# An encoder trunk: unused products in five waits of TensorE, an early table load, an earlier first weight and one square moved

### What does this kernel compute?

```python
for layer in range(2):
    h = h + 0.5 * swiglu(rms_norm(h, norm_ffn1[layer]), gate1, up1, down1)   # inner width 2816
    hn = rms_norm(h, norm_mix[layer])
    # layer 0: windowed attention beside a pooling mixer, one output projection
    # layer 1: Re(2-D DFT over positions and the 256 channels of a group), one output projection
    h = h + mixer(hn)
    h = h + 0.5 * swiglu(rms_norm(h, norm_ffn2[layer]), gate2, up2, down2)
return rms_norm(h, norm_final)[:, 16:]
```

### What was edited?

Before the first tile of h, ScalarE runs one copy of eight columns into a new buffer that nothing reads. The first weights' load is issued behind h's first tile and the second behind the fourth (both stood behind the second), and both engines prepare these weights after tiles one and five instead of two and six. TensorE multiplies ones by ones at five places, with results that nothing reads. For the last tile of the odd layer's norm the square and its addition come ahead of the tile's high and low parts.

```diff
+WARM_UP, WARM_SQUARES, WARM_NORM, WARM_RESULTS = 20, 16, 36, 16
...
+    def last_square(i, m):
+
+        return i == NORMS.index("mix_1") and m == KD - 1
...
@@ SyncE
-            if n == 1:
-                load(0)
-                load(1)
+            if n in (0, 3):
+                load(n // 3)
...
@@ ScalarE, norm_tile (VectorE's is changed alike, with add_square and plain_lo)
+                if last_square(i, m):
+                    squares(i, m, m)
                 if i != norm_of("final"):
                     plain_hi(i, m)
-                squares(i, m, m)
+                if not last_square(i, m):
+                    squares(i, m, m)
...
@@ ScalarE, start (VectorE's loop is changed alike)
+        act.wait_ge(setup_done, 2)
+        A.activation(unused[:, :], minus_half[:, :], ACT.Copy)
         act.wait_ge(gain_in, 16)
         for n, m in enumerate(TILES[0]):
             act.wait_ge(h_in[m], 16)
             norm_tile(0, m)
-            if n in (1, 5):
+            if n in (0, 4):
                 weights_to(n // 4 - 4)
...
@@ TensorE
+        def warm(n, bank, at=0):
+            for _ in range(n):
+                M.matmul(banks[:, bank, at:at + P], ones[:, :], ones[:, :], start=True, stop=True)
...
+                warm(WARM_SQUARES, 3)
                 end_statistics(1)
+                warm(WARM_SQUARES, 0)
                 end_broadcast(1)
...
                 plain_unit(0, u)
+                if u == 3 and not early:
+                    warm(WARM_SQUARES, 7)
                 if u == (1 if early else 3):
                     statistics(i)
...
         pe.wait_ge(setup_done, 2)
-        for n in range(WARM_UP):
-            M.matmul(banks[:, 7, 0:P], ones[:, :], ones[:, :], start=True, stop=True)
+        warm(WARM_UP, 7)
         ffn(0, norm_of("ffn1_0"))
...
                 for i, (t0, rows, s) in enumerate(FT_TILES):
+                    if cd == len(FIRST_CD):
+                        pe.wait_ge(var_done, norm_of("mix_1") + 1)
+                        warm(WARM_NORM, STAT)
                     if cd >= len(FIRST_CD):
                         pe.wait_ge(cd_done, cd - 3)
...
+        warm(WARM_RESULTS, 0)
         pe.wait_ge(pd_done, pd)
```

More of the change, by code:

```diff
@@ L292 @@
 EARLY = (1, 2)
-WARM_UP = 20
+WARM_UP, WARM_SQUARES, WARM_NORM, WARM_RESULTS = 20, 16, 36, 16
 SUMS = ("T1", "T2", "T3", "N4")
@@ L394, in build @@
     rstd_tok = sb("rstd_tok", [P, KD])
+    unused = sb("unused", [P, KD])
     WL, XF, AC = NS * QUARTER, 7 * KP * TH, 7 * 2 * TH
@@ L1371, in norm_tile @@
             else:
+                if last_square(i, m):
+                    add_square(i, m)
                 if i != norm_of("final"):
                     plain_lo(i, m)
-                add_square(i, m)
+                if not last_square(i, m):
+                    add_square(i, m)
         def late_squares(f, n0, n1):
```

### What does the profiler show before the change?

One profiled execution on the slowest core, in us unless ns is written; L12 is line 12 of the kernel. 1 busy time (PEld: TensorE's weight loads), 2 busy tenths in 40 slices (PEclk: granted clock), 3 DMA queues, 4 the chain that ended last, 5 costly groups with the idle time before them and its releaser, 6 DMA issues.

```text
span 2479.8 us, 37500 instructions
## 1 busy us (share of the span) xinstructions
PE 2400.6 (97%) x13364; PEld 2332.4 (94%) x13364; DVE 1783.9 (72%) x3332; ACT 1272.2 (51%) x2424; POOL 394.7 (16%) x450
## 2 busy tenths in 40 slices
PE   8999999999899999999999999999999999999998
PEld 8999999999579999999999999999989999999997
DVE  7877877653745867867657886886655887787766
ACT  7555555531644555554545455455543655455553
POOL 1111111106001111111101111111112211111110
PEclk9999999999999999999999999999999999999999
DMA  5455555522014455555534555555421455555553
GB/s 160 108 114 125 118 115 123 116 89 73 18 26 94 101 118 121 108 119 121 122 98 81 125 111 119 119 119 119 105 73 43 122 111 119 121 119 121 126 116 121
DMA packets 144761, 265.19 MB, mean 107 GB/s; under 512 B 16448, under 2 KB 29120, under 8 KB 144448
## 3 DMA queue, kind: packets, MB, share of 16 engines
q1 hardware_dynamic: 92160, 167.34, 24.0%
q0 software_dynamic: 52416, 95.44, 23.3%
HBM read 259.44 MB, written 3.28 MB: 106 GB/s over the span
## 4 chain that ended last, share of the span: by engine, by line
PE 75%; DVE 13%; issue 6%; ACT 5%; DMA 0%; POOL 0%; DVEq 0%; SPq 0%; ACTq 0%; POOLq 0%
PE banks L2055 13%; PE banks L2056 13%; PE banks L2057 13%; PE banks L1969 13%; PE banks L2074 5%; PE banks L2128 5%; PE banks L2130 4%; PE banks L2129 4%; PE banks L1962 3%; DVE act_lo L1496 2%; DVE w_lo L1265 2%; ACT w_hi L850 2%; DVE h L1521 2%; DVE act L1485 1%; DVE w_sum L1257 1%
## 5 line engine op out<-in xcount | busy, mean ns | idle before, releaser
L2055 PE MATMUL banks<-xf_hi,w_hi 128*128 128x400 f32 (+2 forms) x2240 | 767.0, 342 | 11.9 <-ACT p L1051 11.4
L2056 PE MATMUL banks<-xf_lo,w_hi 128*128 128x400 f32 (+2 forms) x2240 | 768.3, 343 | 0.0
L2057 PE MATMUL banks<-xf_hi,w_lo 128*128 128x400 f32 (+2 forms) x2240 | 766.1, 342 | 0.0
L737 POOL DMA_DIRECT2D w_lo<-gate_up_dram x268 | 232.1, 871 | 1378.2 <-ACT w_lo L849 1377.7
L2055 PEld LDWEIGHTS banks<-xf_hi,w_hi 128*128 128x128 f32 x2240 | 421.0, 188 | 17.6 <-DVE w_lo L1265 16.2
L2057 PEld LDWEIGHTS banks<-xf_hi,w_lo 128*128 128x128 f32 x2240 | 423.4, 189 | 0.0
L2056 PEld LDWEIGHTS banks<-xf_lo,w_hi 128*128 128x128 f32 x2240 | 421.5, 188 | 0.0
L850 ACT ACTIVATE w_hi<-w_sum 128x512 fp32r<-128x512 f32 x464 | 285.4, 625 | 201.2 <-DVE w_sum L1249 77.2
L849 ACT ACTIVATE w_lo<-raw 128x512 fp32r<-128x512 f32 x364 | 227.7, 625 | 215.0 <-PE banks L2057 119.5
L1265 DVE TENSOR_TENSOR w_lo<-w_sum,w_hi 128x512 fp32r<-128x512 f32 x464 | 319.7, 689 | 21.5 <-ACT w_hi L850 21.4
L2128 PE MATMUL banks<-act_hi,w_hi 128*128 128x400 f32 (+2 forms) x896 | 311.4, 347 | 23.4 <-DVE act_lo L1496 11.7
(11 more groups left out here) (222 smaller groups left out, 3562.5 us busy)
## 6 DMA issues: line engine op xcount, KB each, us to landing
raw<-gate_up_dram SPq DMA_DIRECT2D x352, 256.0 KB, 4.1
w_lo<-gate_up_dram POOLq DMA_DIRECT2D x268, 256.0 KB, 5.9
raw<-down_dram SPq DMA_DIRECT2D x128, 256.0 KB, 4.6
w_lo<-down_dram POOLq DMA_DIRECT2D x96, 256.0 KB, 6.6
raw<-down_rest_dram SPq DMA_DIRECT2D x80, 192.0 KB, 2.4
raw<-w_in_dram SPq DMA_DIRECT2D x20, 256.0 KB, 3.2
raw<-w_fourier_dram SPq DMA_DIRECT2D x8, 576.0 KB, 3.8
raw<-w_out_dram SPq DMA_DIRECT2D x16, 256.0 KB, 3.3
```

The lines of the kernel that those rows point to most:

```text
L737: pool.dma_start(w_lo[:, n % NS, 0:u.cols], source(LOADS[u.of[u.kind]].what), accum_op=ALU.add).then_inc(low_made[n % NS], 16)
L2055: M.matmul(out, a_hi, b_hi, start=fresh and k == 0, stop=False, skip_group_check=True)
L2056: M.matmul(out, a_hi, b_lo, start=False, stop=False, skip_group_check=True)
L2057: ins = M.matmul(out, a_lo, b_hi, start=False, stop=k == KP - 1, skip_group_check=True)
```

### How fast was the old version?

| | |
|---|---|
| time, median of 3 runs | 2482.33 us (2481.13 to 2485.15) |
| profiled execution, its time and its span | 2481.65 us, 2479.8 us |
| TensorE busy | 2400.6 us (97%) |
| VectorE, ScalarE, GpSimd busy | 1783.9 us (72%), 1272.2 us (51%), 394.7 us (16%) |
| chain of waits | TensorE 75%, VectorE 13%, issue 6%, ScalarE 5% |
| granted clock over the span | 0.992 |
| granted clock from 1849 to 1854 us | 0.50 |
| DMA from 11 to 14.8 us | 407 GB/s |
| ScalarE's first table load, from 4.55 us on | 1.28 us |

### What did the forecast say?

TensorE, busy 97% of the span with 75% of the chain of waits, was taken as the bound. Terms of -0.5, 3.5, 1.1, 0.2 and 2.9 made 7.2 us, shaded to 6.2: 2488.5 us, between 2484 and 2493.5.

### Faster or slower?

Change in run time: +0.39%.

The changed kernel took 2490.93 us, the median of six runs (2486.33 to 2493.26); the kernel before took 2482.44 us beside it. The ratio of the runs is 1.0039, with a 95% interval of 1.0028 to 1.0049 (the medians by themselves give 1.0034): the change made the kernel slower by 0.3 to 0.4%.

The account below looks back on a forecast made before the run.

Parts of the forecast that it names:

- The price of a product: One unused product, two passes over 128 columns of float32, costs 0.22 to 0.24 us; 16 take about 3.5, 36 about 7.9.
- The last lead: Last feed-forward's lead: statistics follow 72 products with no wait, so 16 unused products are added whole, a 3.5 us loss.
- The end: Before the last squares and broadcast: products delay the broadcast by 3.7 us, full clock returns 0.8, a 2.9 us loss.
- The odd layer: 36 products in TensorE's 3.81 us pause lose 1.1 us; those before the results lose 0.2 us.
- the 36 products in the layer's pause: Odd layer: products end near 1852.7, 3.5 us behind the old restart; with 2.4 of slow clock regained, 1.1 us lost.
- the 16 before its results: Odd layer, before the results: products fill a wait and delay work that VectorE paces, a 0.2 us loss.
- the 2.4 us of lower clock: Odd layer after the pause: TensorE runs at 0.50 of its clock for 5.5 us, which costs 2.4 us.
- The start: Before the first statistics: weights come earlier, later tiles of h no sooner, products stand before the statistics; gain 0.5 us.
- The early table load: At the start ScalarE loses 1.28 us of table load before h and waits 1.36 us for h's third tile.
- The sum: Whole kernel: -0.5 + 3.5 + 1.1 + 0.2 + 2.9 = 7.2 us slower, shaded to 6.2.

### Why was the prediction right, and which terms were too small?

The main cause of the measured outcome is the unused products: they take longer than the waits they were put into. With all of them left out and the rest of the change kept, the kernel took 2482.5 us, a ratio of 1.0000 (0.9991 to 1.0009) to the kernel before; with the products alone put into the kernel before it took 2493.06 us, a ratio of 1.0041 (1.0028 to 1.0053), beside 1.0039 for the whole change.

*The price of a product.* It was put at 0.22 to 0.24 us, from a broadcast of two passes over its columns; the trace shows 3.57 us for 16, 0.223 us each, in two records of 111.6 ns. The Trainium skill, page "TensorE: Matmul & The Clock Gate", section "Wait — 56ns, not 53.3ns?", gives 55.6 ns for a product of 128 columns at the upper clock, and the Trainium skill, page "FP8 and Floating Point Precision", section "TensorE Precision Notes", counts four passes for true float32. Four times 55.6 would be 222 ns, an estimate from these two pages of the Trainium skill, and the trace agrees. No run tried a product of fewer passes, or smaller groups.

*The last lead.* In the lead of the last feed-forward (its first blocks of weights) the prediction saw the statistics, TensorE's sums of the squares, follow at once, so that 16 products cost their whole 3.5 us. They cost 3.57 us in the trace, and with them alone left out the kernel took 2486.17 us, 4.8 less.

*The end.* Predicted were 2.9 us: 3.7 of delay less 0.8 for a broadcast at the upper clock. From the last product of the feed-forward to VectorE's scaling the changed kernel took 9.38 us, and 6.60 us without these products: 2.78. The time without them was 2486.71 us, 4.2 less.

*The odd layer.* These are the terms that were mis-sized: 1.1 us for the 36 products in the layer's pause and 0.2 for the 16 before its results, 1.3 together; the layer is 2.5 us longer in the trace. In the pause TensorE waits for a bank that VectorE empties with the norm's factor; it stood for 3.81 us and then ran at the lower clock. The prediction took the 2.4 us of lower clock as wholly regained. The restart comes 3.75 us later than before (1852.91 against 1849.16 us) and the first product with the tables 2.46 later, so only 1.3 came back. The rest stands for the most part in a second wait, 0.94 us, for a bank that VectorE empties behind a part of the tables, and that part stands behind the tile which the products delay. In the kernel before TensorE ran slowly enough to meet no such wait. With these 36 products alone left out the kernel took 2487.63 us, 3.3 less. The 16 before the results stand in a wait of 1.93 us and take about 3.6; the prediction held that they mostly delay work that VectorE paces. From the layer's statistics to the end of the last lead's first blocks it takes 119.26 us without any product of the change and 120.82 with these 16 alone in the layer: some 1.6 us, from one trace of each.

*The start.* Predicted was a gain of 0.5 us, since the later tiles of h cannot land sooner; the statistics started 0.25 us earlier. VectorE's last sum ended 0.70 us earlier, and the products stood 0.5 us beyond it. What the prediction did not see is that the clock can fall there: without the products TensorE waited 2.96 us, and the granted clock then averaged 0.72 from 33 to 39 us, where it is 1.00 with them; the broadcast started 1.75 us later. So the start is the one place where the traces show a group that earned something, measured against a kernel whose clock fell there; in the profiled execution of the kernel before it did not fall. This may be part of why the single removals (4.8, 4.2 and 3.3 us) add up to 12.3 us, more than the 8.4 of all together. The rest is not explained; the intervals of these ratios are 2 us or more to either side.

*The early table load.* It takes 1.28 us at 0.74 us instead of 4.55, and buys little, since ScalarE then waits for h. The Trainium skill, page "ScalarE: Activation LUTs", section "What ACT_TABLE_LOAD costs", gives about 1283 ns for the load and about 1380 ns for a drain at every switch to a different set; the load agrees, and no such drain shows here, at the kernel's first load: the next copy starts at 2.04 us, 0.02 after the load's end.

*The sum.* The terms made 7.2 us and the forecast 6.2; the medians differ by 8.5 us. It was shaded the wrong way, and the odd layer's terms were short by over 1 us. *What nobody had counted* is the new buffer of 32 bytes in each partition: the tiles behind it move, the last feed-forward gets some 2.4 us shorter by it (4.0 in the trace of the buffer alone, 470.6 instead of 474.6 us from its broadcast to the first half's last statistics, of which some 1.6 are a stretch at the lower clock that one kernel with the buffer shows too) and the attention layer some 2 us longer. Alone it left the time as it was, 2482.94 us and a ratio of 1.0003 (0.9994 to 1.0012). That the two cancel was luck for the forecast. And it makes one trace misleading: the two profiled executions differ by only 4.7 us, because the -4 us of the last feed-forward stands in that difference, and because the profiled execution is the fastest of six.

### What carries over to other kernels?

What unused work takes beyond the wait it stands in, counted with the product's own duration and with its passes, is lost unless the clock pays for it; where the chain shows no wait at all, every product is lost time. Weigh it against what the lower clock costs at that place (here 2.4 us in the odd layer, 0.8 at the end, some 1.6 at the start), and ask whether a faster TensorE only meets the next wait. Every group tried here was longer than its wait, so whether a shorter one keeps the clock up, and gains, is not shown. And when a buffer is added, time the kernel with the buffer alone, before a difference in a far stage is put down to the change.

### What did the runs show of the hardware that was not expected?

Moving the tiles by 32 bytes of each partition changed how many products TensorE does at the upper clock and without a wait: 519 instead of 514 in 90 us of the last feed-forward, with 384 columns each. The attention layer moved the other way, 232.75 against 230.72 us. The products are the same, and no run here tells which tile's place it is.

The clock does not fall after every wait of a given length: after 1.79 us of waiting for the first statistics it stayed at the upper level in the profiled execution of the kernel before, and after 1.72 us at the same place it fell in the kernel with the new buffer alone, whose broadcast started at 39.26 instead of 37.82 us. Nor is a short wait safe: behind 0.57 us ahead of the odd layer's statistics it stayed up in the kernel before, and behind 0.56 us at the same place it was at a mean of 0.66 from 1843 to 1848 us in the kernel with the products alone.
